# Hi/lo products with 512 moving columns issued as two products of 256 columns

## The edit

A new helper `wide` does the three products on columns 0 to 255 of the bank and then on 256 to 511; all callers with 512 moving weight columns use it in place of `three`. The second half begins without `start`. `up_unit` runs its loop over k once for each 256 tokens of the output. The diff is cut: six more callers (`out_held`, `down_by_tile`, `down_held`, `pe_down_norm4`, the second gate unit in `pe_head`, `rows_by_tile`) change `three` to `wide` just as `down_unit` does.

```diff
--- before.py
+++ after.py
@@ -448,6 +448,12 @@
             nc.tensor.matmul(out_ap, l_hi, r_lo, start=False, stop=False)
             return first, nc.tensor.matmul(out_ap, l_lo, r_hi, start=False, stop=stop)
 
+        def wide(out_ap, l_hi, l_lo, r_hi, r_lo, start, stop):
+
+            first = three(out_ap[:, 0:SEQ], l_hi, l_lo, r_hi[:, 0:SEQ], r_lo[:, 0:SEQ], start, False)[0]
+            return first, three(out_ap[:, SEQ:2 * SEQ], l_hi, l_lo, r_hi[:, SEQ:2 * SEQ], r_lo[:, SEQ:2 * SEQ],
+                                False, stop)[1]
+
         def begun(pe, first):
 
             if not pe.released:
@@ -468,12 +474,15 @@
             for f in range(2):
                 if f:
                     second_half(pe)
-                for k in range(KT):
-                    c = f * 1024 + k * P
-                    first, last = three(outs[f], hi[:, c:c + P], lo[:, c:c + P], x_hi[:, k, toks[f]],
-                                        x_lo[:, k, toks[f]], k == 0, k == KT - 1)
-                    if f == k == 0:
-                        begun(pe, first)
+                n_x, tok0 = outs[f].shape[1], toks[f].start or 0
+                for n in range(0, n_x, SEQ):
+                    x = slice(tok0 + n, tok0 + n + SEQ)
+                    for k in range(KT):
+                        c = f * 1024 + k * P
+                        first, last = three(outs[f][:, n:n + SEQ], hi[:, c:c + P], lo[:, c:c + P], x_hi[:, k, x],
+                                            x_lo[:, k, x], k == 0, k == KT - 1)
+                        if f == n == k == 0:
+                            begun(pe, first)
             last.then_inc(on(sem), pe.gives(sem))
 
         def up_unit_early(pe, outs, x_hi, x_lo, sem, behind_norm):
@@ -513,7 +522,7 @@
                     for c in range(len(outs[t])):
                         w = slice(j * width + c * 512, j * width + (c + 1) * 512)
                         x = slice(t * P, (t + 1) * P)
-                        first, last = three(outs[t][c], x_hi[:, ks[j], x], x_lo[:, ks[j], x], hi[:, w], lo[:, w],
+                        first, last = wide(outs[t][c], x_hi[:, ks[j], x], x_lo[:, ks[j], x], hi[:, w], lo[:, w],
                                             first_k and j == 0, last_k and j == n_k - 1)
                         if j == t == c == 0:
                             begun(pe, first)
...
@@ -2000,7 +2009,7 @@
                     if n == 0 and k == 2:
                         second_half(pe)
                     w = slice(512 * k, 512 * k + 512)
-                    first, last = three(ps[banks[n]][:, :], h_hi_[:, k, x], h_lo_[:, k, x], hi[:, w], lo[:, w],
+                    first, last = wide(ps[banks[n]][:, :], h_hi_[:, k, x], h_lo_[:, k, x], hi[:, w], lo[:, w],
                                         k == 0, k == 3)
                     if n == k == 0:
                         begun(pe, first)
...
```

More of the change, by code:

```diff
@@ L536, in out_held @@
                         w = slice(512 * k, 512 * k + 512)
-                        first, last = three(out(c, t), x_hi[:, k0 + k, x], x_lo[:, k0 + k, x], hi[:, w], lo[:, w],
+                        first, last = wide(out(c, t), x_hi[:, k0 + k, x], x_lo[:, k0 + k, x], hi[:, w], lo[:, w],
                                             False, k == 3)
@@ L551, in down_by_tile @@
                         w = slice(j * D + c * 512, j * D + (c + 1) * 512)
-                        first, last = three(ps[2 * c + t][:, :], h_hi[:, FT - 2 + j, x], h_lo[:, FT - 2 + j, x],
+                        first, last = wide(ps[2 * c + t][:, :], h_hi[:, FT - 2 + j, x], h_lo[:, FT - 2 + j, x],
                                             hi[:, w], lo[:, w], False, j == 1)
@@ L571, in down_held @@
                             w = slice(j * D + c * 512, j * D + (c + 1) * 512)
-                            first, last = three(ps[2 * c + t][:, :], h_hi[:, f, x], h_lo[:, f, x], hi[:, w], lo[:, w],
+                            first, last = wide(ps[2 * c + t][:, :], h_hi[:, f, x], h_lo[:, f, x], hi[:, w], lo[:, w],
                                                 False, n == j == 1)
@@ L1909, in product @@
                     w = slice(512 * k, 512 * k + 512)
-                    first, last = three(ps[4 * c + t][:, :], h_hi_[:, k, x], h_lo_[:, k, x], hi[c][:, w], lo[c][:, w],
+                    first, last = wide(ps[4 * c + t][:, :], h_hi_[:, k, x], h_lo_[:, k, x], hi[c][:, w], lo[c][:, w],
                                         k == 0, k == 3)
@@ L2108, in pe_head @@
                     w = slice(512 * k, 512 * k + 512)
-                    first, last = three(ps[t][:, :], zt_hi[:, 4 + k, x], zt_lo[:, 4 + k, x], hi[:, w], lo[:, w],
+                    first, last = wide(ps[t][:, :], zt_hi[:, 4 + k, x], zt_lo[:, 4 + k, x], hi[:, w], lo[:, w],
                                         False, k == 3)
@@ L2506, in rows_by_tile @@
                     w = slice(512 * j, 512 * j + 512)
-                    first, last = three(outs[t], x_hi[:, k, x], x_lo[:, k, x], hi[:, w], lo[:, w],
+                    first, last = wide(outs[t], x_hi[:, k, x], x_lo[:, k, x], hi[:, w], lo[:, w],
                                         first_k and j == 0, last_k and j == 3)
```

## What the kernel has to compute

```python
def hybrid_layer(x, w_in, ..., w_out, ..., w_up, ..., w_down, ...):   # twice
    proj = x @ w_in                                   # q, k, v, gates of two mixers
    ...
    x = layer_norm(DEEPNORM_ALPHA * x + jnp.concatenate([o_a, o_b], -1) @ w_out, ln1_g, ln1_b)
    hid = causal_dwconv(x @ w_up, ffn_conv_w) + ffn_conv_b
    gate, val = jnp.split(hid, 2, -1)
    return layer_norm(DEEPNORM_ALPHA * x + (jax.nn.silu(gate) * val) @ w_down, ln2_g, ln2_b)

def second_block(x, c, ctx, c_ctx, ada_w, ...):       # retention layer, then neighbourhood layer
    mod = silu(c) @ ada_w[i] + ada_b[i]; ...
    p = h @ w_in                                      # for latent and context tokens
    y = mixer(...) @ w_o
    x = layer_norm_2(DN_ALPHA * x + g1 * y, ...)
    x = layer_norm_2(DN_ALPHA * x + g2 * (jnp.square(jax.nn.relu(h @ mlp_w1)) @ mlp_w2), ...)
    ... the same for ctx in the first of the two layers
```

## Where the time went without the edit

| | |
|---|---|
| median of 3 runs | 2028.79 us (2020.75 to 2042.35) |
| the profiled execution's span | 2021.3 us |
| TensorE matmul busy | 1950.9 us, 97%, 12571 instructions |
| TensorE weight loads busy | 1599.0 us, 79%, 12571 instructions |
| VectorE busy | 1253.6 us, 62% |
| ScalarE busy | 855.3 us, 42% |
| chain that ended last | PE 82%, of it 24% in each of the three lines of `three`; DVE 8%; DMA 4% |
| DMA | mean 149 GB/s |

### One profiled run, no edit

The page is one execution under the profiler, slowest core; times in us unless marked ns, Lnnn a source line. Parts: engine busy times, 40 slices in busy tenths (PEclk is TensorE's granted clock), DMA queues, the critical chain, the costliest instruction groups (busy, mean ns, idle before and its releaser), DMA issues.

```text
span 2021.3 us, 32271 instructions
## 1 busy us (share of the span) xinstructions
PE 1950.9 (97%) x12571; PEld 1599.0 (79%) x12571; DVE 1253.6 (62%) x2079; ACT 855.3 (42%) x1426; POOL 176.3 (9%) x182
## 2 busy tenths in 40 slices
PE   9999999999999999999999998999999999988997
PEld 7766999787579988777777777888888787667996
DVE  6666887576578857444445577444445824867667
ACT  6442665354336655222322234222222433854442
POOL 2012000002010001000000005000000420302000
PEclk9999999999999999999999999999999999999999
DMA  9588665465977655232212223233332262636662
GB/s 254 167 320 290 188 188 207 136 190 198 344 234 193 199 188 176 78 101 64 83 62 89 78 63 125 85 103 92 94 104 86 81 156 95 91 88 199 186 187 83
DMA packets 328072, 300.49 MB, mean 149 GB/s; under 512 B 35142, under 2 KB 248466, under 8 KB 327968
## 3 DMA queue, kind: packets, MB, share of 16 engines
q1 hardware_dynamic: 322960, 283.22, 46.5%
q0 software_dynamic: 5008, 15.82, 2.3%
HBM read 297.85 MB, written 1.15 MB: 148 GB/s over the span
## 4 chain that ended last, share of the span: by engine, by line
PE 82%; DVE 8%; DMA 4%; ACT 2%; issue 1%; POOL 1%; SPq 1%; DVEq 0%; ACTq 0%; POOLq 0%
PE ps L447 24%; PE ps L449 24%; PE ps L448 24%; DVE w_lo L429 2%; PE ps L2101 2%; DMA raw<-in_ada_w 2%; DMA nb<-in_nat_rpb 2%; PE ps L598 1%; PE ps L2082 1%; ACT w_hi L422 1%; SPq L2495 1%; ACT xf L1802 1%; PE ps L492 1%; DMA raw<-in_w_in 0%; DVE small L1879 0%
## 5 line engine op out<-in xcount | busy, mean ns | idle before, releaser
L429 DVE TENSOR_TENSOR w_lo<-raw,w_hi 128x1024 fp32r<-128x1024 f32 x428 | 522.7, 1263 | 331.6 <-ACT w_hi L422 331.3
L422 ACT ACTIVATE w_hi<-raw 128x1024 fp32r<-128x1024 f32 x428 | 428.8, 1052 | 537.1 <-PE ps L447 452.5
L447 PE MATMUL ps<-zt_hi,w_hi 128*128 128x512 f32 (+1 forms) x816 | 276.4, 339 | 9.9 <-DVE hh_lo L2410 4.5
L448 PE MATMUL ps<-zt_lo,w_hi 128*128 128x512 f32 (+1 forms) x816 | 275.4, 338 | 0.0
L449 PE MATMUL ps<-zt_hi,w_lo 128*128 128x512 f32 (+1 forms) x816 | 275.2, 337 | 0.0
L447 PE MATMUL ps<-xt_hi,w_hi 128*128 128x256 f32 x864 | 239.1, 277 | 1.9 <-DVE w_lo L429 1.8
L449 PE MATMUL ps<-xt_hi,w_lo 128*128 128x256 f32 x864 | 238.6, 276 | 0.0
L448 PE MATMUL ps<-xt_lo,w_hi 128*128 128x256 f32 x864 | 238.6, 276 | 0.0
L447 PEld LDWEIGHTS ps<-zt_hi,w_hi 128*128 128x128 f32 x816 | 154.3, 189 | 30.3 <-issue 6.7
L449 PEld LDWEIGHTS ps<-zt_hi,w_lo 128*128 128x128 f32 x816 | 155.3, 190 | 18.3
L448 PEld LDWEIGHTS ps<-zt_lo,w_hi 128*128 128x128 f32 x816 | 154.5, 189 | 18.2
(11 more groups left out here) (392 smaller groups left out, 3328.0 us busy)
## 6 DMA issues: line engine op xcount, KB each, us to landing
raw<-in_mlp_w SPq DMA_DIRECT2D x128, 512.0 KB, 4.5
raw<-in_ada_w SPq DMA_DIRECT2D x96, 512.0 KB, 7.2
raw<-in_w_up SPq DMA_DIRECT2D x88, 512.0 KB, 5.2
raw<-in_w_in SPq DMA_DIRECT2D x56, 512.0 KB, 4.9
raw<-in_ret_w_in SPq DMA_DIRECT2D x48, 512.0 KB, 4.3
raw<-in_w_down SPq DMA_DIRECT2D x44, 512.0 KB, 4.1
raw<-in_nat_w_in SPq DMA_DIRECT2D x24, 512.0 KB, 5.1
raw<-in_w_out SPq DMA_DIRECT2D x16, 512.0 KB, 7.4
```

The costliest lines, as they stand in the source:

```text
L422: nc.scalar.activation(w_hi[:, t, w], raw[:, s, w], ACT.Copy).then_inc(on("w_hi"), act.gives("w_hi"))
L429: nc.vector.tensor_tensor(w_lo[:, t, w], raw[:, s, w], w_hi[:, t, w].bitcast(F32), ALU.subtract).then_inc(on("w_split"), dve.gives("w_split"))
L447: first = nc.tensor.matmul(out_ap, l_hi, r_hi, start=start, stop=False)
L448: nc.tensor.matmul(out_ap, l_hi, r_lo, start=False, stop=False)
```

## Timing with the edit

The kernel now needs 0.87% more time.

The changed kernel takes 2046.5 us (median of 17 runs, 2036.48 to 2057.67) against 2028.79 us before (17 runs, 2020.75 to 2042.35). The ratio is 1.0087, with a 95% interval from 1.0071 to 1.0104: slower by 0.9%, 17.7 us.

The account below looks back on a forecast made before the run. TensorE was taken to bound the kernel where the change acts. 4800 products at 4.4 ns less gave 21 us, about half taken: 10 us, all on the path, so 2018 us, range 2003 to 2040 us.

Parts of the forecast that it names:

- What bounds the kernel: Where the change acts, TensorE, busy without a gap from 1400 to 1500 us; one product's cost passes straight into the time.
- one every 113 ns: Stretch of nearly all 256 columns: 885 starts in 100 us, so two halves cost 226 ns against 230.
- the sum of 4.4 ns gained on each of 4800 products: 1600 calls in six groups of 512-column products, three products each; 21 us less, about half taken: 10 us.
- The counts of starts: 434 starts of 512 columns and 885 of 256 in 100 us windows, giving 230 and 113 ns.
- Missing records: Either stretch's count may lack a few records; 1% missing would eat half of the 21 us, so 10 us taken.
- The named danger: Doubled TensorE instructions late outside short loops, or costlier unit starts: 10 ns per pair, about 2077 us; over 1% slower 0.12.

## Afterwards

### Why the prediction was wrong

The prediction was 2018 us, 10 us faster, because two products of 256 columns would start every 226 ns where one of 512 started every 230. The measured change is 17.7 us slower, ratio 1.0087. The main cause is that the two products of 256 columns started every 232.2 ns with weights moving, and the one that they replace every 229.4.

- **What bounds the kernel was right.** TensorE is the limit where the change acts, and the price of a product goes straight into the time: with the second block's tokens and the first block's hidden tiles 64 bytes further on, and nothing else changed, the split kernel took 61.7 us more than the unsplit one, and 4896 products times (2 x 119.7 - 227.2) ns is 60 us.
- **The step that failed: "one every 113 ns" as the price of any product of 256 columns.** It came from one stretch, in which the first block's tokens move, and the sum of 4.4 ns gained on each of 4800 products (21 us, of which 10 were taken) rests on it. A 256-column stream has two steady paces in this kernel, 113.3 and 117.8 ns, and the split products ran at a mix, 2 x 116.1 ns with weights moving and 2 x 115.5 with tokens moving, against 229.4 and 233.3 ns for the products that they replace. That is 3696 x 2.8 ns = +10 us and 1200 x -2.2 ns = -3 us, the main part of the loss. Splitting the products with moving weights alone cost 14.9 us, and splitting those with moving tokens alone gained 3.4 us.
- **The slow pace stood in the trace of before.** In the last MLP, where 256 tokens move, a window of the kernel before shows the count below; in the first block's up projection it shows the other one. The first is (10.28 us) / 87 = 118 ns, the second (20.28 us) / 179 = 113.3 ns.

```profile
1865.00:1875.00 10.00, 10.00 (x87) 1.00 0.78 208
...
300.00:320.00 20.00, 20.00 (x179) 1.00 0.60 185
```

- **What sets the paces is how the stationary and the moving operand lie to each other in SBUF.** "Distance" is the start of the stationary block less that of the moving columns, modulo 256 bytes. Streams of products alone, of 256 and of 512 columns, took 120.0 and 226.7 ns at distance 0, 113.3 or 117.8 and 233.3 ns at 64, and 117.8 and 228.7 ns at 192. The kernel has 64 with tokens moving and 192 with weights moving; where 64 unused bytes brought it to 0, it ran at 120.0 and about 226.7 ns. At 192, three quarters of the split products, 512 columns are cheaper than at 64, and 256 columns are slow behind a pause (30 of 33 stretches of the changed kernel) and otherwise keep the pace of the stretch before (20 of 20). That is why 48% of all steps were slow and not all. The distance is not the whole rule: in a stream whose tile rows lay 2176 bytes apart 512 columns took 234.5 ns at distance 0.
- **The counts of starts were read a little off, with little effect.** The prediction divided 100 us by the 434 and 885 products counted in two windows, but a count holds what is under way at a window's edges too. Corrected, the stretches ran at 231.3 and 113.3 ns, not 230 and 113, so this error was against the gain and small. Missing records, the doubt that halved the gain, are not seen: the matmuls grew by exactly the 4896 of the change (the 4800 of the prediction left out one group of 96).
- **The named danger, a doubled instruction stream that does not arrive in time, is not the main cause, but it probably took a few microseconds at one place.** It is not the price of a product: splitting the token products alone, with 1200 more pairs of load and matmul, made the kernel 0.3% faster, and with the same two instruction streams the price of the split rose from 17.7 to 61.7 us when two times 64 unused bytes moved the tiles. But instruction packets rose from 73 to 110, and near 1001 us the changed kernel's TensorE stood still for 3.7 and 2.1 us while two of them came in, where the kernel before paused 0.2 us; half clock followed for 10.2 us and cost its products some 2.4 us. All four profiles with every product split show these two pauses (5.1 to 5.8 us together) and half clock right behind them; those with a part or none split don't. That TensorE waited for instructions there is argued from this, not tested.
- **What is left.** Of the 13.4 us between the two profiled spans the paces give +8 us, time in which TensorE had nothing under way +3.6 us (the new pause, less some shorter waits elsewhere), and products at 1.2 GHz instead of 2.4 +2 us. In the timed runs the mean granted clock of the kernels with every product split was lower than that of the unsplit kernel with its tiles at the same places, on the same chip: 0.990 against 0.993 with the halves next to each other, 0.991 against 0.993 with all tiles moved by 32 bytes, 0.992 against 0.993 with the second block's tiles moved by 64 (the changed kernel itself had 0.989). As an estimate, 0.001 to 0.003 of 2030 us is 2 to 6 us, but the unsplit kernel as it was had 0.992 on the last of these chips too, so the smallest of these differences may be nothing. The untouched token products of the first block ran at 113.5 ns in the kernel before and at 115.3 to 115.7 in five variants that left their instructions and their distance as they were, and at 113.6 to 114.0 in the three others (one of the two paces more often, some 5 us), so a difference below that between two kernels can't be put down to their text. Why the two paces exist, and what picks one at an entry, wasn't found.

The Trainium skill, in "TensorE: Matmul & The Clock Gate", section "Back-to-back issue gap", gives as the isolated gap of one matmul 262 cycles for 256 columns and 518 for 512; an estimate from these is that a split costs 2.5 ns a product. It says itself that pairs of weight load and matmul are spaced otherwise. The streams here, which are such pairs with a new stationary block for every product, took 272 to 288 and 544 to 563 cycles of 2.4 GHz. The same page, section "Step-by-step: what each phase is for", says that loading weights takes no read bandwidth from the running matmul, since TensorE has two read ports; by that the place of one operand relative to the other should not matter. Here it did, with 120.0 against 113.3 ns, and the measurement decides; whether it is the reading of SBUF that depends on it, no run here shows.

### What to carry to other kernels

The price of a matmul of one width is not one number: read the start-to-start distance in every stage that has that width, with both operand roles, before it enters a sum. Where TensorE is the limit, try where the stationary and the moving tile lie to each other: twice 64 unused bytes made this kernel 0.6% faster with 512 columns, and its split version 1.6% slower (1.0251 / 1.0087). In this kernel 512 columns and a distance that is a multiple of 256 bytes belong together, since each product then costs its columns plus 13.3 ns; with 256 columns that distance is the worst of the four measured. Measure it with your own tiles: with rows of 2176 bytes the same distance gave the slowest 512 columns of all. And where a change makes the code of an engine much longer, look for pauses behind which packets of instructions come in.

### What the runs showed of the hardware

- fp32r products with a new stationary block each take, from start to start, 120.0 (256 columns), 146.7 (320), 173.3 (384) and 226.7 ns (512) at distance 0 modulo 256 bytes, whether ScalarE, VectorE and DMAs work beside them or not. This is for tile rows 2048 bytes apart; with 2176 bytes 512 columns took 234.5 ns.
- At a distance of 64, 256 columns take 113.3 or 117.8 ns and 512 columns 233.3 ns; at 192, 117.8 (113.3 when inherited) and 228.7 ns, and 320 and 384 columns the 146.7 and 173.3 ns of distance 0. At 0 the wide product is at its best and the narrow one at its worst.
- A stretch of 256 columns at 192, directly behind one at 192 or 64, kept the pace of that one in 12 of 12 segments of a stream and 20 of 20 stretches of the changed kernel.
- Moving all tiles of the kernels together by 32 bytes changed none of the paces 113.3, 117.8, 229 and 233.3 ns.
- Where the granted clock was half (1.2 GHz), in the traces of before and after, the step of a 256-column product is 213 ns and that of a 512-column one 427 ns, exactly their columns: nothing is added there.
